# Final norms with positions on partitions, a split output store, an earlier mean product, and delta-net transposes on VectorE

**Profiler page.** One profiled execution on the slowest core, in us unless ns is written; L12 is line 12 of the kernel. 1 busy time (PEld: TensorE's weight loads), 2 busy tenths in 40 slices (PEclk: granted clock), 3 DMA queues, 4 the chain that ended last, 5 costly groups with the idle time before them and its releaser, 6 DMA issues.

```text
span 3409.3 us, 40555 instructions
## 1 busy us (share of the span) xinstructions
PE 3138.5 (92%) x16806; PEld 2469.9 (72%) x16806; DVE 1850.6 (54%) x2620; ACT 1175.7 (34%) x1803; POOL 222.6 (7%) x195
## 2 busy tenths in 40 slices
PE   7999998899999899999888999979988888978996
PEld 5787866678777588886456888777656887767774
DVE  5645566455554443443756757352654444458874
ACT  4323334333333222223443222243544323333332
POOL 2000100100010100000100000100001221000001
PEclk9999998999999999999889999999988999989998
DMA  3333322232333123232003545232110000323321
GB/s 131 118 114 107 105 82 69 82 124 89 116 112 116 56 87 99 87 105 90 1 31 130 180 160 184 88 131 69 53 50 20 2 2 2 111 99 119 119 96 74
DMA packets 87038, 307.59 MB, mean 90 GB/s; under 512 B 8743, under 2 KB 22567, under 8 KB 84680
## 3 DMA queue, kind: packets, MB, share of 16 engines
q1 hardware_dynamic: 86856, 305.01, 26.3%
HBM read 290.29 MB, written 14.68 MB: 89 GB/s over the span
## 4 chain that ended last, share of the span: by engine, by line
PE 79%; DVE 13%; ACT 5%; issue 2%; POOL 0%; DMA 0%; DVEq 0%; POOLq 0%; ACTq 0%; SPq 0%
PE bank L324 78%; DVE w_lo L333 2%; PE bank L327 1%; DVE x_tiles L333 1%; DVE hy_U L333 1%; ACT w_hi L330 1%; DVE a_hy_root L347 1%; DVE rstd L347 1%; ACT L330 1%; DVE rms L347 0%; DVE hy_T L333 0%; DVE hy_x L341 0%; DVE a_hy_taps L333 0%; DVE hy_q_lo L333 0%; DVE x_tiles L341 0%
## 5 line engine op out<-in xcount | busy, mean ns | idle before, releaser
L324 PE MATMUL bank<-h_lo,w_hi 128*128 128x512 f32 x2504 | 1026.5, 410 | 108.4 <-DVE w_lo L333 80.0
L324 PE MATMUL bank<-h_hi,w_hi 128*128 128x512 f32 x2504 | 1006.9, 402 | 0.0
L324 PE MATMUL bank<-h_hi,w_lo 128*128 128x512 f32 x2504 | 1006.2, 402 | 0.0
L333 DVE TENSOR_TENSOR w_lo<-w_raw,w_hi 128x1024 fp32r<-128x1024 f32 (+1 forms) x426 | 554.1, 1309 | 243.8 <-ACT w_hi L330 235.6
L324 PEld LDWEIGHTS bank<-h_lo,w_hi 128*128 128x128 f32 x2504 | 481.3, 192 | 278.6 <-issue 102.7
L324 PEld LDWEIGHTS bank<-h_hi,w_lo 128*128 128x128 f32 x2504 | 480.2, 192 | 118.2
L324 PEld LDWEIGHTS bank<-h_hi,w_hi 128*128 128x128 f32 x2504 | 481.2, 192 | 114.3 <-issue 3.4
L330 ACT ACTIVATE w_hi<-w_raw 128x1024 fp32r<-128x1024 f32 (+1 forms) x426 | 458.8, 1093 | 213.9 <-PE bank L324 143.5
L333 DVE TENSOR_TENSOR tmp<-bank,rstd 128x512 f32<-128x512 f32 x96 | 66.2, 690 | 312.5 <-PE bank L324 312.5
L333 POOL TENSOR_TENSOR rms<-rms,square 128x512 f32<-128x512 f32 x63 | 86.9, 1379 | 1677.0 <-ACT square L330 1676.3
L330 ACT ACTIVATE x_tiles<-bank 128x256 f32<-128x256 f32 (+2 forms) x204 | 90.9, 446 | 204.8 <-PE bank L324 200.6
(11 more groups left out here) (380 smaller groups left out, 4247.5 us busy)
## 6 DMA issues: line engine op xcount, KB each, us to landing
w_raw<-in_ffn_gate SPq DMA_DIRECT2D x88, 512.0 KB, 4.3
w_raw<-in_ffn_up SPq DMA_DIRECT2D x88, 512.0 KB, 3.4
w_raw<-in_ffn_down SPq DMA_DIRECT2D x64, 704.0 KB, 4.1
w_raw<-in_dft_f SPq DMA_DIRECT2D x24, 512.0 KB, 3.4
w_raw<-in_e_mod SPq DMA_DIRECT2D x24, 512.0 KB, 3.6
w_raw<-in_o_mod SPq DMA_DIRECT2D x24, 512.0 KB, 3.5
w_raw<-in_e_na SPq DMA_DIRECT2D x20, 512.0 KB, 3.2
w_raw<-in_e_dn SPq DMA_DIRECT2D x20, 512.0 KB, 3.3
```

Source lines behind the costliest of these rows:

```text
L324: return self.issue(lambda e: e.matmul(out, lhs, rhs, start=start, stop=stop, **kw))
L333: return self.issue(lambda e: e.tensor_tensor(out, a, b, op))
```

**Timings so far.**

| what | value |
|---|---|
| time, median of 3 | 3401.57 us (3396.24 to 3406.37) |
| the profiled execution's own time | 3411.1 us |
| its span | 3409.3 us |
| TensorE busy | 3138.5 us (92%) |
| VectorE, ScalarE, GpSimd busy | 1850.6, 1175.7, 222.6 us |
| TensorE's pause at the start of block b2 | 1822.91 to 1838.02 us |
| norm before the odd layer: last square ends, first projection starts | 2996.82, 3009.96 us |
| last projection ends | 3383.46 us |
| reciprocal of the last norm | 3.36 us |
| last scaling ends | 3402.62 us |

**Reference program.**

```python
def rmsnorm_2(s, g):
    s32 = s.astype(jnp.float32)
    return (s32 * lax.rsqrt(jnp.mean(s32 * s32, axis=-1, keepdims=True) + EPS)).astype(s.dtype) * g

def gated_delta_chunked(q, k, v, g, beta, s0):
    ...
    gc = jnp.cumsum(g, axis=-1)
    decay = jnp.where(incl, jnp.exp(jnp.where(incl, diff, 0.0)), 0.0)
    kb = k * beta[..., None]
    vb = v * beta[..., None]
    lmat = jnp.where(strict, jnp.einsum('bhncd,bhnsd->bhncs', kb, k) * decay, 0.0)
    rhs = jnp.concatenate([vb, kb * jnp.exp(gc)[..., None]], axis=-1)
    sol = lax.linalg.triangular_solve(lmat, rhs, left_side=True, lower=True, unit_diagonal=True)
    u, w = sol[..., :dv], sol[..., dv:]
    aqk = jnp.einsum('bhncd,bhnsd->bhncs', q, k) * decay

    def step(s, inp):
        qi, ki, ui, wi, gi, ai = inp
        v_new = ui - jnp.einsum('bhck,bhkv->bhcv', wi, s)
        o = (jnp.einsum('bhck,bhkv->bhcv', qi * jnp.exp(gi)[..., None], s)
             + jnp.einsum('bhcs,bhsv->bhcv', ai, v_new))
        glast = gi[..., -1]
        s = s * jnp.exp(glast)[..., None, None] + jnp.einsum(
            'bhck,bhcv->bhkv', ki * jnp.exp(glast[..., None] - gi)[..., None], v_new)
        return s, o
```

**Change tried.**

- In the norm before the odd layer and the last norm, the sum of the last square is taken out of GpSimd's chain: TensorE takes the mean of the sum of seven and of the last square as columns, 128 positions on partitions, by eight products with one column. Root and reciprocal are of 128x4, and four products against the identity spread the result to a bank, from which it is read. The root's table is asked for one tile earlier.
- The output goes out in four stores of two tiles, each behind its tiles.
- In blocks a2 and b2 the mean product stands half way through the first two projections instead of behind them, and the third weight chunk is split ahead of the block (b1 and the odd layer too). The attention's stage issues loads one name further on.
- In the delta net the transposes of levels 2 to 32 are made on VectorE, in blocks of 32x32 (what is not zero then lies in the blocks on the diagonal); level 64 keeps its transpose on TensorE. The masked triangles are made on GpSimd. The product of kb with the inverse, its copy and the product of that with the state are replaced by a product of k with the state, which is scaled and added to vb on VectorE, so that vn is one product.

```diff
+    def norm_columns_pe(self, pe, tag):
+        ...
+        for t in range(4):
+            at = slice(t * P, (t + 1) * P)
+            pe.mm(ap[:, t:t + 1], self.rms[:, at], mean, True, False)
+            last = pe.mm(ap[:, t:t + 1], self.sq.tiles[KT % 2][:, at], mean, False, True)
+        last.then_inc(*done("psum_full", ("norm", tag)))
+        ap = self.psum(pe, ("rstd", tag), 7)
+        pe.wait_ge(*on("rstd_cols", tag))
+        for t in range(4):
+            last = pe.mm(ap[:, t * P:(t + 1) * P], self.rstd_cols[:, t:t + 1].to_broadcast([P, P]), self.const("ident"))
+        last.then_inc(*done("psum_full", ("rstd", tag)))
...
+                    self.project_both(pe, (f"{tag}_gate0", f"{tag}_up0"), self.h, ("h_lo", tag),
+                                      half_way=(lambda: self.norm_finish_pe(pe, tag)) if tag != "b1" else None)
...
+        self.lo_upto(v, f"{nxt}_up0")
...
-        sp.wait_ge(*self.end["dve", "end"])
-        sp.dma(self.dram["out"], self.x[:, :, :]).then_inc(*landed("out_stored"))
-        sp.wait_ge(*on("out_stored"))
+        for i in range(4):
+            sp.wait_ge(*on("out_tile", 2 * i + 1))
+            sp.dma(self.dram["out"][:, 2 * i:2 * i + 2, :], self.x[:, 2 * i:2 * i + 2, :]).then_inc(*landed(f"out_stored{i}"))
...
             for s in self.LEVELS[:-1]:
-                pe.wait_ge(*(on("dn_xt1", i) if s == 2 else on("dve_drain", ("dn_y", i, s // 2))))
-                halves(("dn_x", i, s), lambda r, c, o: pe.mm(o, XT[r, c], ident[r, r]))
-                yield
                 ct = self.tmp.at(("dn_ct", i, s))
-                pe.wait_ge(*on("act_drain", ("dn_x", i, s)))
+                pe.wait_ge(*on("dn_x", i, s))
                 pe.wait_ge(*on("dn_ct", i, s))
                 halves(("dn_u", i, s), lambda r, c, o: pe.mm(o, ct[r, c], X[r, c]))
+                if s == 2 and qt is not None:
+                    four(("dn_kq", i), lambda h, o: pe.mm(o, kt[:, h, :], qt[:, h, :]))
+                if s == 4:
+                    pe.wait_ge(*(on("dve_drain", ("dn_s", (d, n - 1))) if n else on("dn_state0")))
+                    four(("dn_ks", i), lambda h, o: pe.mm(o, kt[:, h, :], S_[d][:, h, :]))
...
-            pe.wait_ge(*on("dn_kb", i))
-            four(("dn_w", i), lambda h, o: pe.mm(o, w["kb"][:, h, :], w["XT"][:, h, :]))
...
-            for h in range(4):
-                o = ap[:, h * P:(h + 1) * P]
-                pe.mm(o, w["XT"][:, h, :], w["vb"][:, h, :], True, False)
-                last = pe.mm(o, w["wT"][:, h, :], S_[d][:, h, :], False, True)
+            pe.wait_ge(*on("dve_drain", ("dn_ks", i)))
+            four(("dn_v", i), lambda h, o: pe.mm(o, w["XT"][:, h, :], w["vb"][:, h, :]))
...
+                if s == 8:
+                    use = ("dn_ks", i)
+                    ...
+                    for h in range(4):
+                        v.stt(w["vb"][:, h, :], self.bank(use)[:, h * P:(h + 1) * P], c[:, 2, h:h + 1], w["vb"][:, h, :], ALU.mult, ALU.add)
...
+                if s < 32:
+                    v.wait_ge(*on("dve_drain", use))
+                    v.transpose(X, XT).then_inc(*done("dn_x", i, 2 * s))
...
+            def triangle(s):
+                ...
+                g.tt(c4(tmp.at(("dn_ct", i, s))[:, 0:256]), c4(lt), m4(f"lev{d}_{s}", 64), ALU.mult).then_inc(*done("dn_ct", i, s))
```

More of the change, by code:

```diff
@@ L356, in memset, with transpose @@
         return self.issue(lambda e: e.memset(out, value))
+    def transpose(self, out, in_):
+        return self.issue(lambda e: e.transpose(out, in_))
     def dma(self, out, in_):
@@ L502, in restart @@
             r.restart()
+    read_by = {("rstd", "o"): ("h_scaled", "odd", KT - 1)}
     def psum(self, pe, use, bank=None):
@@ L508, in psum @@
         if bank in self.bank_use:
-            pe.wait_ge(*self.ev.drained(self.bank_use[bank]))
+            last = self.bank_use[bank]
+            pe.wait_ge(*(self.ev.on(*self.read_by[last]) if last in self.read_by else self.ev.drained(last)))
         self.bank_use[bank], self.where[use] = use, bank
@@ L590, in project_both @@
         for k in range(kt):
+            if k == kt // 2 and half_way is not None:
+                half_way()
             pe.wait_ge(*self.ev.on(*ready, k))
@@ L672, in norm_square_act, with norm_sum_pool @@
         a.act(self.sq.tiles[(m - 1) % 2][:, :], self.x[:, m, :], ACT.Square).then_inc(*done("norm_square", tag, m))
-    def norm_sum_pool(self, g, tag):
+    def norm_sum_pool(self, g, tag, upto=KT):
         on, done = self.ev.on, self.ev.done
-        for m in range(1, KT):
+        for m in range(1, upto):
             g.wait_ge(*on("norm_square", tag, m))
@@ L694, in norm_finish_dve, with norm_table_act, norm_columns_act, norm_columns_dve @@
         v.recip(self.rstd[:, :], self.rms[:, :]).then_inc(*self.ev.done("rstd", tag))
+    def norm_columns_pe(self, pe, tag):
+        on, done = self.ev.on, self.ev.done
+        ap = self.psum(pe, ("norm", tag), 0)
+        mean = self.const("mean_d")[:, 0:1]
+        pe.wait_ge(*on("norm_sum", tag, KT - 2))
+        pe.wait_ge(*on("norm_square", tag, KT - 1))
+        for t in range(4):
[8 more added lines that the diff above has]
+        last.then_inc(*done("psum_full", ("rstd", tag)))
+    def norm_table_act(self, a):
+        a.act(self.rstd_cols[:, 0:1], self.eps[:, 0:1], ACT.Sqrt)
+    def norm_columns_act(self, a, tag):
+        a.wait_ge(*self.ev.on("psum_full", ("norm", tag)))
+        a.act(self.rstd_cols[:, :], self.bank(("norm", tag))[:, 0:4], ACT.Sqrt,
+              bias=self.eps[:, 0:1]).then_inc(*self.ev.done("act_drain", ("norm", tag)))
+    def norm_columns_dve(self, v, tag):
+        v.wait_ge(*self.ev.on("act_drain", ("norm", tag)))
+        v.recip(self.rstd_cols[:, :], self.rstd_cols[:, :]).then_inc(*self.ev.done("rstd_cols", tag))
+        v.wait_ge(*self.ev.on("psum_full", ("rstd", tag)))
     def start_sp(self, sp):
@@ L2626, in steps @@
             v.wait_ge(*on("act_drain", ("dn_d", i)))
[L2627 to L2629 removed]
             v.wait_ge(*on("psum_full", ("dn_kk", i)))
[L2631 to L2633 removed]
+            v.tt(fl(w["aq"]), self.bank(("dn_kk", i)), fl(w["lt"]), ALU.mult).then_inc(*done("dve_drain", ("dn_kk", i)))
             v.wait_ge(*on("dve_drain", ("dn_kk", i)))
@@ L2637, in steps @@
             for r in (one, two):
-                v.tt(c4(lt)[r, :, :], beta[r, :, r], w["lt"][r, :, r], ALU.mult)
-            v.tt(c4(off), beta[one, :, two], w["lt"][one, :, two], ALU.mult).then_inc(*done("dve_drain", ("dn_bb", i)))
-            yield
+                v.tt(c4(lt)[r, :, :], beta[r, :, r], w["aq"][r, :, r], ALU.mult)
+            v.tt(c4(off), beta[one, :, two], w["aq"][one, :, two], ALU.mult).then_inc(*done("dve_drain", ("dn_bb", i)))
             v.wait_ge(*on("dve_drain", ("dn_bb", i)))
@@ L2643, in steps @@
             v.settle()
-            v.tt(c4(XT), m4("ident64"), c4(XT), ALU.subtract).then_inc(*done("dn_xt1", i))
+            v.tt(c4(XT), m4("ident64"), c4(XT), ALU.subtract)
+            v.settle()
+            v.transpose(X, XT).then_inc(*done("dn_x", i, 2))
+            yield
             for s in self.LEVELS[:-1]:
[L2646 to L2650, removed]
-                yield
+                if s == 4 and qt:
+                    v.wait_ge(*on("psum_full", ("dn_kq", i)))
+                    v.tt(fl(w["aq"]), self.bank(("dn_kq", i)), fl(w["lt"]), ALU.mult).then_inc(*done("dve_drain", ("dn_kq", i)))
+                if s == 8:
+                    use = ("dn_ks", i)
+                    v.wait_ge(*on("psum_full", use))
+                    v.wait_ge(*on("dn_vb", i))
+                    v.wait_ge(*on("dn_beta", i))
+                    for h in range(4):
+                        v.stt(w["vb"][:, h, :], self.bank(use)[:, h * P:(h + 1) * P], c[:, 2, h:h + 1], w["vb"][:, h, :], ALU.mult, ALU.add)
+                    v.last.then_inc(*done("dve_drain", use))
+                yield
+                use = ("dn_y", i, s)
+                v.wait_ge(*on("psum_full", use))
+                v.wait_ge(*on("dn_x", i, s))
+                v.tt(XT, XT, self.bank(use)[:, 0:256], ALU.subtract).then_inc(*done("dve_drain", use))
+                if s < 32:
+                    v.wait_ge(*on("dve_drain", use))
+                    v.transpose(X, XT).then_inc(*done("dn_x", i, 2 * s))
                 yield
[L2653 to L2656, removed]
+            v.wait_ge(*on("dn_ct", i, 32))
             v.memset(w["XT"][two, :, one], 0.0).then_inc(*done("dn_xt_zero", i))
@@ L2714, in steps @@
             for s in self.LEVELS:
[L2715 to L2719, removed]
+                if s == 64:
+                    use = ("dn_x", i, s)
+                    a.wait_ge(*on("psum_full", use))
+                    a.act(X[one, :], self.bank(use)[one, 0:256], ACT.Copy).then_inc(*done("act_drain", use))
+                    yield
                 r = slice(0, P) if s < 64 else two
@@ L2722, in steps @@
                 a.wait_ge(*on("psum_full", use))
-                if s == 2:
```

(78 more changed lines are left out.)

49 lines of the change are left out of this document (17 added, 32 removed).

**Predicted.** Only waits on TensorE's path were taken to count. Gains of 32 (delta net) + 6 + 6 + 5 + 10 + 1 = 60 us gave 3341.6 us; predicted 3341 us, range 3320 to 3366.

**Effect.** New time over old: 0.9861, so faster.

The changed kernel took 3353.31 us (median of 4, 3352.18 to 3355.1) against 3400.34 us (3396.24 to 3406.37): 47.0 us less, ratio 0.9861, 95% interval 0.9844 to 0.9878. The profiled execution of the changed kernel has a span of 3350.5 us. The spans differ by 58.8 us, more than the times, because the profiled execution of before (3411.1 us) lies 11 us above its median: in the recurrent block, which has the same instructions in both, its granted clock was 0.91 against 0.98, and it lost 7.4 us there (457.67 to 570.23 against 457.89 to 563.05). So stages are compared one by one.

The account below looks back on a forecast made before the run.

Parts of the forecast that it names:

- The delta net: Largest stage: fewer TensorE transposes and products, less VectorE's latency in each level; 32 us credited, not 45.
- VectorE's latency: Delta net levels: subtraction, then transpose, stays in each level, so 32 us of the stage are credited, not 45.
- The transposes: Delta net: 960 of 1056 identity matmuls go, 1.17 us a level, at most 35 us over six tile pairs and five levels.
- The algebra: Delta net: product with kb, its ScalarE copy and half the work before vn go; k with the state joins the loop.
- The masks on GpSimd: Delta net: masks at some 0.7 us arrive late, 1.5 us more on each of 30 levels: 3415 us; slower 0.03.
- the 28 us of the other gains: Forecast gains outside the delta net: 6 and 6 at a2 and b2, 5 odd layer's norm, 10 end, 1 other third splits.
- The norms of a2 and b2: Second feed-forward norms: earlier mean product and third split save about 6 us at a2, about 6 of 15 at b2.
- The odd layer's norm: Norm before the odd layer loses the last GpSimd sum, the table load and a wide reciprocal: 5 us.
- the other third splits: Third weight chunk split ahead in the other blocks: 1 us.
- The end: Last norm and store: reciprocal, GpSimd sum, 4.21 us issue, half the 6.7 us store go; eight narrow products added: 10 us.

**Why the forecast of 3341 us was right in its direction and 12 us too low.**

The kernel took 3353.3 us, in the range of 3320 to 3366, and 47 us less than before where 60 had been forecast.

The main cause of the 47 us is in two shares. With only the delta net put back to its old form the kernel took 3374.2 us: the delta net gave 21 us. The other 26 us are TensorE's waits at norms and at the end: 7.2 and 6.8 us at the starts of blocks a2 and b2, 3.0 and 3.4 at the odd layer's start, 5.6 at the end, read between the same events of the two traces.

- **The delta net, forecast 32 us, measured 21.** This is the term that was mis-sized. The forecast had three parts: a level of both directions is 96 small matmuls in 3.52 us, a third of them transposes, so 35 us go over 30 levels; the shorter algebra brings the work saved to 45; and VectorE's latency takes 13 of it back. Between the same two events, at a granted clock of 0.91 in both, TensorE's busy time fell by 37.4 us and not by 45, and its idle time rose by 16.2 and not by 13.
- **The transposes.** With them alone moved to VectorE the kernel took 3366.1 us, only 8.1 us less than 3374.2. Their work did go as forecast: in the tile pair that was read, the busy time of the levels, put to the full clock (21.89 us at 0.93, then 17.25 at 0.84), fell by 5.9 us, which is five times 1.17. Two things took it back. TensorE's idle time rose by 17.3 us, because subtraction (409 ns) and transpose (445 ns) follow each other on VectorE before the next product of the same direction can start; the latency alone was 17 us, not 13. And the granted clock of the stage fell from 0.91 to 0.88, so that busy time fell by 24.4 us where some 30 us of work had gone. The clock stood in no term of the forecast.
- **The algebra, forecast to add some 10 us (the 45 less the 35 of the transposes).** With the transposes back on TensorE and all the rest of the delta net's change kept, the kernel took 3378.2 us, 4.0 more than with the old delta net: TensorE's busy time fell by 2.4 us only, and its idle time rose by 4.8. The product with kb and its copy went, but the products of k with q and with the state now stand among the levels. Beside the transposes on VectorE the same algebra shortened the stage by 14.1 us: 13.0 of them busy time, of which the granted clock (0.88 to 0.91) makes some 9, and 1.1 idle time. So the two parts give 8 and -4 us alone and 21 together, and by the traces more than half of what the sum lacks is the clock. Why it was lowest with the transposes alone was not shown.
- **The masks on GpSimd, the strongest way to a slower kernel.** It did not come about: no wait of TensorE in the changed kernel's trace names a mask, and with the masks made on VectorE the delta net's stretch was 299.92 us long against 299.46. (By its own figures, 45 us more less the 28 us of the other gains, this case was 3419 us and not 3415.)
- **What held the products of k with q and with the state back, which the forecast did not ask.** They took their banks from the ring of six, so TensorE waited until VectorE had drained them. With banks 0 and 1 for them, and the second product a level later, the kernel took 3343.9 us, 9.4 less; 3.5 us of the stage's gain are idle time and 6.2 the granted clock. Banks and level were not tried apart.
- **The norms of a2 and b2, forecast 12 us, measured 14.** The forecast counted mean product and third split together. With the mean product back behind the projections and the third split kept, a2 took 76.13 us to its first filter root (69.05 in the changed kernel, 76.28 before) and b2's start 27.81 us (22.20 and 28.95). Without the earlier mean product the split gives next to nothing, as the wait only moves on by one chunk; whether the mean product needs the split was not run.
- **The odd layer's norm and the other third splits, forecast 5 + 1 us, measured 3.0 + 3.4.** The norm lost less, as twelve small products come in for one, and the gap between the first two projections was worth more.
- **The end, forecast 10 us, measured 5.6.** A step failed here by misreading. The chain of waits before showed 4.21 us of "issue" ahead of the mean product, and the forecast took the last projection as done at 3383.46 us. The timeline shows full-speed matmuls until 3389.05 us: the chain had gone through the square of the seventh tile, and the 4.21 us were the eighth projection. The table ahead of the forecast has the same mistake. Without the 4.21 us the forecast's own terms for the end come to about 6. Of what was there, the norm gave 2.1 us and the store 3.5.

**What to carry to other kernels.**

Work taken off the busiest engine is not time saved: the transposes were some 30 us of TensorE's work, and moving them gave 8, as waits for the other engine and a lower granted clock took the rest. Parts of a change are measured alone and together (here 8, -4 and 21), and busy time, granted clock and idle time are read apart before the difference is explained; gaps that look as if new work would fill them were still there when it had come in. A product put into a loop needs a result bank that no slower reader holds up. A reduction that others wait for is tried in the middle of the work before it (12.7 us here), since the other engines' queues carry the next weights' split behind it. A piece of "issue" in a chain of waits is checked in the timeline before its time is counted.

**What the runs showed of the hardware.**

- Behind the wait for VectorE's triangle the granted clock was mostly at its lower level, 1.2 GHz, for some microseconds. In the kernel with the transposes alone TensorE waited 5.53 us, and then 16 small matmuls took 1.12 us; 8 us after the restart the same 16 took 0.68 us. In the changed kernel TensorE was idle for 3.4 of the 6.95 us of that wait, and the mean clock was 0.64 over the 4.75 us behind it in the tile pair shown: the first 16 small matmuls still took 0.68 us, the eight matmuls of the product with q behind them 2.0, against 1.16 at the upper level. In the kernel with the products in their own banks, one tile pair went through at 1.00 with the same front and the same idle time. Over the tile pairs looked at, the mean was 0.52 to 1.00 in the first 5 to 8 us behind the wait. The Trainium skill, "TensorE: Matmul & The Clock Gate", Part 1, says that the array runs at 1.2 GHz by default and that activity releases the upper level; the restarts at 1.12 and then 0.68 us agree, and the pair at 1.00 shows that the fall does not come behind every such wait.
- A product of 128x4 on VectorE went from 153 ns to 1036 ns on the mean, and the subtraction from the identity from 425 to 828 ns (while the product ahead of it went the other way, from 712 to 425 ns, as GpSimd's work lies elsewhere now). The timeline of the changed kernel:

```profile
2747.99 2.61 POOL L333 TENSOR_TENSOR square<-dn_q,x_tiles 128x512 f32<-128x512 f32 x2 [1.79 <-ACT x_tiles L330]
2748.02 1.26 DVE L341 SCALAR_TENSOR_TENSOR dn_cols<-dn_gates,dn_cols 128x4 f32<-128x4 f32 x1
```

  The two GpSimd instructions take 1.3 us each, and the small product ends with the first. It is not the masks: made on VectorE, they left the product at 1035 ns. The Trainium skill, "SBUF — State Buffer", section "SBUF: two separate sides", says that a VectorE instruction with two SBUF inputs and a GpSimd instruction that reads SBUF lock each other out for a whole instruction; this trace agrees, with 1.26 us for a product of four columns. A mask of 128x256 took 0.73 us on GpSimd within the levels, 0.96 at the front of the tile, 785 ns on the mean.
- The same 128x256 took 445 ns as a block transpose and 409 ns as a subtraction, so the transpose cost about what the other passes of its size did (400 to 421 ns). The Trainium skill, "VectorE: DVE Perf Modes", section "The three transpose paths", says that this transpose is made in blocks of 32x32 only; level 64, whose blocks are larger, keeps its TensorE transposes here.
